# The last gate block: three transfers, two row tiles multiplied by a condition widened to tokens, and the second half's product, add and square in two parts

### Which function is being tuned?

```python
mod = jax.nn.silu(c) @ w_ada + b_ada          # gt2 is one of its six parts
...
f = jnp.square(jax.nn.relu(h @ w_ffn1[l])) @ w_ffn2[l]
x = x + gt2 * f
...
return rmsnorm(x, g_final)                    # x * rsqrt(mean(x * x) + EPS) * g
```

### Which lines change?

- The last block comes in three transfers: row tiles 4 and 5 together, then row tile 6, then row tile 7.
- GpSimd writes c_tok, which holds the condition of row tiles 6 and 7 repeated for each of the 128 tokens.
- Row tiles 4 and 5 of the second half go through the rows, the bias add and the spread as before. Row tiles 6 and 7 are multiplied with c_tok and added onto the spread gate in PSUM, so that they need no bias add and no spread.
- The spread of the first half stands ahead of block 2's matmuls, and the add of the first half ahead of the second bias add.
- The second half's product, add and square are cut in two parts of 256 columns.

```diff
 
 THIN_FROM, UNDER_WAY = 24, 3
 HALVES = 4
+
+DIRECT = 2
 
 DVE_TILES = AT - 2
 POOL_TILE, ACT_TILE = AT - 2, AT - 1
...
 
 FIRST, SECOND_BANK = slice(0, BANK), slice(BANK, D)
 
+LAST_ADDS = (slice(0, BANK), slice(BANK, BANK + GW), slice(BANK + GW, D))
+
 GATED = ("out_ab", ("ffn", 0), "out_c", ("ffn", 1))
 XN_OF = {n: i for i, n in enumerate((N_X, N_HALO, N_CONV, N_FFN0, N_ODD, N_FFN1))}
 
...
         gates = sb("gates", [P, 2, D])
         gate_rows = sb("gate_rows", [P, 2, GW])
         gate_bias = sb("gate_bias", [P, 4, GW])
+        c_tok = sb("c_tok", [P, DIRECT, P])
         broad = sb("broad", [P, 3, D])
         ws_t = sb("ws_t", [P, HEADS, P])
         w_pool = sb("w_pool", [P, AT, P])
...
         var_ready, std_ready, xn_ready = sem("var_ready"), sem("std_ready"), sem("xn_ready")
         gate_rows_ready, gate_half = sem("gate_rows_ready"), sem("gate_half")
         late_full, late_rows, late_gate = sem("late_full"), sem("late_rows"), sem("late_gate")
-        late_second, sum_copied = sem("late_second"), sem("sum_copied")
+        late_direct = [sem(f"late_direct{i}") for i in range(DIRECT)]
+        c_tok_ready, sum_copied = sem("c_tok_ready"), sem("sum_copied")
         halo_made, half_used, x_added = sem("halo_made"), sem("half_used"), sem("x_added")
         scaled = sem("scaled")
         added_ready, rstd_ready = sem("added_ready"), sem("rstd_ready")
...
 
             n = len(ORDER) - 1
             slot_free(n)
-            for half, landed in enumerate((raw_full[n % RING], late_second)):
-                cols = slice(half * D, (half + 1) * D)
+            for lo, hi, landed in ((0, 2, raw_full[n % RING]), (2, 3, late_direct[0]), (3, 4, late_direct[1])):
+                cols = slice(lo * BANK, hi * BANK)
                 sp.dma_start(raw[:, n % RING, cols], I["stream"][n, :, cols]).then_inc(landed, 16)
             sp.wait_ge(out_ready[0], 1)
             sp.dma_start(O["y"][:, FIRST], xn[:, FIRST]).then_inc(y_stored, 16)
...
                 g.tensor_scalar(pool_diag[:, tap % POOL_DIAGS, :], ident, vec[:, w:w + 1], None, ALU.mult)\
                     .then_inc(pool_diag_ready, 1)
 
+            pool.wait_ge(c_silu, 1)
+            for i in range(DIRECT):
+                for c, lo, hi in LIVE:
+                    k = KT - DIRECT + i
+                    own.step(g.tensor_copy(c_tok[:, i, lo:hi], cT[:, k, c:c + 1].broadcast_to([P, hi - lo])))
+            own.after()
+            pool.sem_inc(c_tok_ready, 1)
+
             pool.wait_ge(tok_ready, 4)
             g.dma_start(O["state"][0:LOADED, :], hist[0:LOADED, :]).then_inc(state_stored, 16)
             g.dma_start(O["state"][LOADED:LOADED + TAIL, :], hist[P - TAIL:P, :]).then_inc(state_stored, 16)
...
                 for name in ("late_gate", "late_gate_2", "late_gate_3"):
                     take(name)
 
-                def rows(n, k, half, src, width, first=False):
+                def rows(n, k, half, src, width, first=False, stop=False):
                     for grp in range(GROUPS):
                         at_ = src + grp * width
                         mm = nc.tensor.matmul(out[32 * grp:32 * grp + 32, half, 0:P], cT[:, k, :],
-                                              raw[:, n % RING, at_:at_ + P], start=first, stop=(k == KT - 1),
+                                              raw[:, n % RING, at_:at_ + P], start=first, stop=(stop or k == KT - 1),
                                               skip_group_check=True)
                     return mm
 
-                def spread(half):
+                def spread(half, last):
 
                     pe.wait_ge(late_rows, half + 1)
                     for grp in range(GROUPS):
                         part = slice(32 * grp, 32 * grp + 32)
                         mm = nc.tensor.matmul(late_gates[:, grp, half * P:(half + 1) * P], sel[part, :],
-                                              gate_rows[part, 1, half * P:(half + 1) * P], start=True, stop=True,
+                                              gate_rows[part, 1, half * P:(half + 1) * P], start=True, stop=last,
                                               skip_group_check=True)
-                    mm.then_inc(late_gate, 1)
+                    if last:
+                        mm.then_inc(late_gate, 1)
+
+                def direct(n, i, signal):
+
+                    pe.wait_ge(late_direct[i], 16)
+                    for grp in range(GROUPS):
+                        src = (2 + i) * BANK + grp * P
+                        mm = nc.tensor.matmul(late_gates[:, grp, P:2 * P], c_tok[:, i, :], raw[:, n % RING, src:src + P],
+                                              start=False, stop=(i == DIRECT - 1), skip_group_check=True)
+                        if signal and grp % 2:
+                            mm.then_inc(late_gate, 1)
 
                 n = BLOCK_OF[("late", 0)]
                 raw_landed(pe, n)
...
                 for kk in range(4):
                     mm = rows(n, 4 + kk, 0, kk * BANK, P)
                 mm.then_inc(late_full, 1)
+                spread(0, True)
                 n = BLOCK_OF[("late", 2)]
                 raw_landed(pe, n)
                 for kk in range(2):
-                    rows(n, 4 + kk, 1, kk * BANK, P)
-                spread(0)
-                pe.wait_ge(late_second, 16)
-                for kk in range(2, 4):
-                    mm = rows(n, 4 + kk, 1, kk * BANK, P)
+                    mm = rows(n, 4 + kk, 1, kk * BANK, P, stop=(kk == 1))
                 mm.then_inc(late_full, 1)
-                spread(1)
+                spread(1, False)
+                pe.wait_ge(c_tok_ready, 1)
+                direct(n, 0, False)
+                direct(n, 1, True)
 
             def product(name, out, k0, act, first, last, signal=True):
 
...
             full(act, ("ffn", 1))
             sc.activation(xn[:, SECOND_BANK], sum_[:, SECOND_BANK], ACT.Copy).then_inc(sum_copied, 1)
 
-            squares, with_eps = [stat[:, N_FINAL, i:i + 1] for i in (14, 17)], stat[:, N_FINAL, 18:19]
-            for b in range(2):
+            squares, with_eps = [stat[:, N_FINAL, i:i + 1] for i in (12, 13, 14)], [stat[:, N_FINAL, i:i + 1] for i in (17, 18)]
+            for b, cols in enumerate(LAST_ADDS):
 
                 act.wait_ge(x_added, 2 * len(GATED) - 1 + b)
-                cols = slice(b * BANK, (b + 1) * BANK)
                 own.step(sc.activation(xn[:, cols], x[:, cols], ACT.Square, scale=D ** -0.5, accum_out=squares[b]))
                 own.after()
-                if b == 0:
-                    own.step(sc.activation(with_eps, squares[0], ACT.Identity, bias=eps[:, :]))
+                if b < len(LAST_ADDS) - 1:
+                    own.step(sc.activation(with_eps[b], squares[b], ACT.Identity, bias=with_eps[0] if b else eps[:, :]))
             own.after()
-            sc.activation(stat[:, N_FINAL, 15:16], squares[1], ACT.Sqrt, bias=with_eps).then_inc(added_ready, 1)
+            sc.activation(stat[:, N_FINAL, 15:16], squares[2], ACT.Sqrt, bias=with_eps[1]).then_inc(added_ready, 1)
             act.wait_ge(rstd_ready, 1)
             act.wait_ge(scaled, 1)
             sc.activation(xn[:, SECOND_BANK], u[:, SECOND_BANK], ACT.Copy, scale=stat[:, N_FINAL, 16:17]).then_inc(out_ready[1], 1)
...
                     dv.tensor_tensor(gate_rows[:, 1, cols], at("late")[:, half, 0:P], gate_rows[:, 1, cols], ALU.add)\
                       .then_inc(late_rows, 1)
 
-                def product(half, cols):
+                def product(i, half, lo, hi):
+                    cols = LAST_ADDS[i]
                     dve.wait_ge(sum_copied, half + 1)
-                    dve.wait_ge(late_gate, half + 1)
-                    own.step(dv.tensor_tensor(xn[:, cols].rearrange("p (g n) -> p g n", g=GROUPS),
-                                              late_gates[:, :, half * P:(half + 1) * P],
-                                              xn[:, cols].rearrange("p (g n) -> p g n", g=GROUPS), ALU.mult))
+                    dve.wait_ge(late_gate, i + 1)
+                    own.step(dv.tensor_tensor(xn[:, cols].rearrange("p (g n) -> p g n", n=P),
+                                              late_gates[:, lo:hi, half * P:(half + 1) * P],
+                                              xn[:, cols].rearrange("p (g n) -> p g n", n=P), ALU.mult))
                     own.after()
 
                 rows(0)
-                product(0, FIRST)
+                product(0, 0, 0, GROUPS)
+                add(LAST_ADDS[0])
                 rows(1)
-                add(FIRST)
-                product(1, SECOND_BANK)
-                add(SECOND_BANK)
+                product(1, 1, 0, 2)
+                add(LAST_ADDS[1])
+                product(2, 1, 2, GROUPS)
+                add(LAST_ADDS[2])
 
             def ffn_lo(layer, lo, hi):
 
...
             ffn(1)
 
             late_gated_add()
-            dve.wait_ge(x_added, 2 * len(GATED))
+            dve.wait_ge(x_added, 2 * len(GATED) + 1)
```

### Where does the old version spend its time?

How to read it: one execution, slowest core, us unless ns; L and a number is a source line. 1 busy time by engine, 2 the same in 40 slices (tenths; PEclk the granted TensorE clock), 3 DMA queues, 4 the chain that set the end, 5 groups by cost and what they waited for, 6 DMA issues and landing times.

```text
span 441.1 us, 7305 instructions; the slowest of 8 cores (439.2 to 441.1 us)
## 1 busy us (share of the span) xinstructions
PE 366.1 (83%) x2321; PEld 268.2 (61%) x2321; DVE 296.5 (67%) x413; ACT 243.1 (55%) x300; POOL 34.3 (8%) x90
## 2 busy tenths in 40 slices
PE   1384999987666999989999978957929999999992
PEld 0132679855435777768776355744617878878771
DVE  0426678775416887787886546756767789798854
ACT  1104572663306788787874235516335997888842
POOL 8630007300000000000000000000000000000000
PEclk9985999999956999999999758969986999999998
DMA  7999999999999999999999999999999999999981
GB/s 199 325 341 322 352 337 336 347 318 334 343 340 338 341 343 343 336 341 342 342 334 345 331 340 338 345 342 330 332 340 349 342 341 344 337 328 338 345 306 52
DMA packets 20847, 144.20 MB, mean 327 GB/s; under 512 B 2381, under 2 KB 2637, under 8 KB 3785
## 3 DMA queue, kind: packets, MB, share of 16 engines
q1 hardware_dynamic: 20442, 142.82, 95.7%
q0 software_dynamic: 224, 0.66, 0.4%
q10 hardware_dynamic: 144, 0.26, 0.2%
HBM read 142.54 MB, written 1.18 MB: 326 GB/s over the span
## 4 chain that ended last, share of the span: by engine, by line
DMA 84%; PE 6%; DVE 4%; issue 2%; SPq 2%; ACT 1%; DVEq 0%; ACTq 0%
DMA raw<-in_stream 84%; PE psum L611 4%; DVE w_lo L1033 2%; PE psum L626 1%; SPq L386 1%; ACT w_hi L814 1%; PE psum L534 0%; DVE h L1243 0%; SPq L392 0%; DVE xn L1178 0%; DVE ft_lo L1127 0%; PE psum L573 0%; ACT xn L1011 0%; ACT xn L1019 0%; DVE x L1143 0%
## 5 line engine op out<-in xcount | busy, mean ns | idle before, releaser
L1033 DVE TENSOR_TENSOR w_lo<-raw,w_hi 128x1024 fp32r<-128x1024 f32 x172 | 202.6, 1221 | 56.8 <-ACT w_hi L814 52.1
L814 ACT ACTIVATE w_hi<-raw 128x1024 fp32r<-128x1024 f32 x172 | 175.1, 1054 | 93.6 <-DMA raw<-in_stream 69.9
L611 PE MATMUL psum<-w_hi,h_hi 128*128 128x512 f32 x248 | 103.6, 418 | 28.4 <-DVE w_lo L1033 28.1
L611 PE MATMUL psum<-w_lo,h_hi 128*128 128x512 f32 x248 | 100.6, 405 | 0.0
L611 PE MATMUL psum<-w_hi,h_lo 128*128 128x512 f32 x248 | 100.3, 404 | 0.0
L534 PE MATMUL psum<-raw,cT 128*32 128x256 f32 x720 | 54.5, 443 | 28.8 <-DMA raw<-in_stream 28.8
L611 PEld LDWEIGHTS psum<-w_hi,h_hi 128*128 128x128 f32 x248 | 49.1, 198 | 47.8 <-issue 38.0
L534 PEld LDWEIGHTS psum<-raw,cT 128*32 128x32 f32 x720 | 23.7, 121 | 55.4 <-issue 47.1
L611 PEld LDWEIGHTS psum<-w_hi,h_lo 128*128 128x128 f32 x248 | 48.8, 197 | 11.0
L611 PEld LDWEIGHTS psum<-w_lo,h_hi 128*128 128x128 f32 x248 | 49.1, 198 | 9.7
L611 PE MATMUL psum<-w_hi,ft_hi 128*128 128x512 f32 x96 | 38.7, 403 | 3.5 <-DVE w_lo L1033 3.5
(11 more groups left out here) (137 smaller groups left out, 270.6 us busy)
## 6 DMA issues: line engine op xcount, KB each, us to landing
raw<-in_stream SPq DMA_DIRECT2D x133, 1024.0 KB, 9.3
raw<-in_stream SPq DMA_DIRECT2D x2, 512.0 KB, 8.8
x<-in_x SPq DMA_DIRECT2D x1, 512.0 KB, 8.9
ws_t<-in_ws_t SPq DMA_DIRECT2D x1, 512.0 KB, 26.7
w_pool<-in_w_pool SPq DMA_DIRECT2D x1, 256.0 KB, 23.1
out_y<-xn SPq DMA_DIRECT2D x1, 256.0 KB, 2.4
out_y<-xn ACTq DMA_DIRECT2D x1, 256.0 KB, 2.7
slot<-in_slot SPq DMA_DIRECT2D x1, 197.0 KB, 34.2
```

Source lines behind the costliest of these rows:

```text
L611: mm = nc.tensor.matmul(out[:, b, :], act[a][:, k0 + kk, :], w[c][:, piece * BANK:(piece + 1) * BANK], start=(first and kk == 0 and i == 0 ...
L814: sc.activation(w_hi[:, (2 * s + half) % HALVES, :], raw[:, n % RING, half * D:(half + 1) * D], ACT.Copy)\
L1033: dv.tensor_tensor(w_lo[:, buf, :], raw[:, n % RING, half * D:(half + 1) * D], w_hi[:, buf, :].bitcast(F32), ALU.subtract).then_inc(lo_rea ...
```

### How fast was the old version?

| | |
|---|---|
| time, median of 3 runs | 442.77 us |
| span of the profiled execution, slowest core | 441.1 us |
| time of the profiled execution itself | not listed apart; the runs took 442.77, 454.84 and 442.71 us |
| spans of the 8 cores | 439.2 to 441.1 us |
| busy: PE, DVE, ACT, POOL | 83%, 67%, 55%, 8% |
| chain that ended last | DMA 84%, PE 6%, DVE 4% |
| the last large stretch of transfers in the chain | 422.23 to 430.63 us |
| granted TensorE clock, 430.7 to 433.8 us | 1.00 |
| granted TensorE clock, 433.8 to 441.1 us | 0.70 |
| last scaling of the output on ScalarE starts | 437.17 us |

### What was expected?

Bound by the weight stream up to 430.63 us, then by a chain on TensorE, VectorE and ScalarE; +1.45 us (first product), +0.4 us (halves) and -0.25 us (square) gave +1.6 us: 444.4 us, range 443.1 to 445.6 us.

### Did it help?

Run time went up by 0.75%.

| | before | after |
|---|---|---|
| median | 442.77 us | 445.95 us |
| range | 442.39 to 454.84 us, 5 runs | 445.71 to 446.74 us, 5 runs |
| ratio, 95% interval | | 1.0075 [1.0064, 1.0085] |
| span of the profiled run, slowest core | 441.1 us (core 1) | 444.1 us (core 6) |
| spans of the 8 cores | 439.2 to 441.1 us | 440.8 to 444.1 us |

The kernel became 3.2 us slower. One run of the kernel before, at 454.84 us, was in the chip's slower state; the ratio leaves it out. The shift of the chain from DMA to PE comes from which core the page shows: on core 6 the share of DMA is 53% before and 56% after. Before, the slowest core (1) waited for its last transfers. After, core 6 had all of them in time. So two cores that wait for no transfer are compared: core 6 in both traces, whose late matmuls start at 428.39 us before and at 428.29 us after.

The account below looks back on a forecast made before the run.

Parts of the forecast that it names:

- The step that failed: Direct matmuls behind the second spread: eight full 128x128 ones, priced at the convolution's pace, one start every 0.22 us.
- The six direct matmuls ahead of the first product: Behind the second spread: six take 1.3 us, so the first quarter's product starts at about 435.35 us, +1.45 us.
- The second bias add: On VectorE, behind the first half's add: starts at about 433.15 us, 0.3 us later than before.
- The 0.3 us by which the first product was to come earlier: First half's product starts at about 431.65 us, since its spread no longer stands behind eight rows matmuls.
- The two halves: Last products and adds: two of each on 256 columns, some 0.43 us each, end 0.4 us later behind their start.
- the shorter square: Last square at the kernel's end: covers half the columns, -0.25 us.
- The cut transfer: Last transfer, ahead of the last rows matmul: cutting it removes at most the 0.17 us wait.
- The strongest way to "not slower": Direct matmuls overlap spread and transfers, half a microsecond seen, shorter square pays: 442.8 us; within 2% got 0.97.

### Why was the prediction wrong?

The time before was 442.77 us, the prediction 444.4 us (443.1 to 445.6 us), the measured time 445.95 us. Slower was right, and so was its place, the last stretch behind the weight stream. The size was off by a factor of two: +1.6 us was said, +3.2 us came. In what follows, the bias add is VectorE's on the gate rows, the spread is the matmul with the 0/1 matrix behind it, and the direct matmuls are the eight of full width with the widened condition.

The main cause: the change puts eight full-width fp32 matmuls on the chain that ends the kernel, in place of narrow ones that use 32 columns each, and lets TensorE pause for 1.4 us ahead of them, after which it runs them at half clock on half of the cores. With the narrow matmuls put back alone, and all the rest of the change kept, the kernel was 1.0013 times [0.9998, 1.0028] the time of the kernel before, where the whole change gave 1.0075 and, on another chip, 1.0051. The filled pause below shows the half clock apart from the rest. From the first late matmul to the last scaling, on cores that wait for no transfer, the traces give this account:

| | us |
|---|---|
| kernel before | 8.35 |
| order of VectorE's work and the halves (full change but narrow matmuls) | 8.97 |
| the full-width matmuls, granted clock 1.00 | 10.52 |
| the same, granted clock 0.50 | 11.84 |

Point by point:

- **The step that failed: the direct matmuls were priced at the pace of the convolution, 0.22 us each, and that pace was read at full clock.** Behind the pause the granted clock fell to 0.50 on four of eight cores, and the wait for the first product (a quarter of the output columns) took 2.57 us on one of them and 2.88 us on three, instead of 1.55 us: up to 1.33 us that the sum did not hold. With the pause filled by five matmuls whose result nobody reads, the direct ones ran at 1.00 on all eight cores, in two profiled runs; on one chip this made the kernel 0.8 us faster than the change itself (95% interval 0.2 to 1.4 us). What the half clock adds to the time is less than 1.33 us, since the kernel ends with its slowest core. In the profiled run the slowest core at full clock ended at 443.2 us and the slowest of all at 444.1 us. By this, of the 3.0 us that the span grew, 0.9 us are the clock's and 2.1 us would have come without it; that is worked out from one run. Added to the 442.77 us before, those 2.1 us give about 444.9 us, which is still within the range. So the clock is the term that took the time out of it, and the smaller misses below make up the rest. Why the clock fell on these four cores and not on the others stays open. The 0.70 that the page before gives for 433.8 to 441.1 us would not have told it: on its core 1 the clock was at 1.00 where the new matmuls were to run and fell later. On core 2 of the same run, behind its last spread, it was already at 0.50:

```profile
core 1: us, PE busy (x) PEld busy (x) DVE busy (x) ACT busy (x) POOL busy (x), PEclk, DMA share, GB/s
433.80:435.90 2.10, 0.00 (x0) 0.00 (x0) 1.72 (x3) 1.43 (x4) 0.00 (x0) 1.00 0.03 8
core 2: us, PE busy (x) PEld busy (x) DVE busy (x) ACT busy (x) POOL busy (x), PEclk, DMA share, GB/s
433.80:435.70 1.90, 0.00 (x0) 0.00 (x0) 1.31 (x2) 1.18 (x4) 0.00 (x0) 0.50 0.00 0
```

- **The six direct matmuls ahead of the first product were said to take 1.3 us** and start 0.35 us behind the spread. At full clock they started 0.43 us behind it, and the product followed 1.71 us after their start, where 1.4 us was said. The records come at the pace that was read; the end of the last matmul had not been counted. This is 0.4 us.
- **The second bias add was said to be 0.3 us later.** It was 0.54 us later. The 0.3 us by which the first product was to come earlier were not there. That gain had been read from a core that waited for its last transfers, whose spread stood 0.62 us behind the bias add; on a core that didn't wait it stood 0.44 us behind, before and after alike. With the bias add put back ahead of the first half's add, the 0.54 us came back in the trace.
- **The two halves were said to cost 0.4 us and the shorter square to give back 0.25 us.** From the product's start to the last scaling it was 3.26 us and is 3.38 us: +0.12 us, as said (+0.15).
- **The cut transfer was said to bring at most 0.17 us.** The core before that waited this long isn't the one that sets the end after. No run here has the cut alone, so its own worth stays open. With all of the change but the direct matmuls the ratio was 1.0013, or 0.6 us, and the tail of a core that waits for no transfer grew by 0.62 us; that leaves no gain of the cut to be seen.
- **The strongest way to "not slower"** was that the full-width matmuls overlap with the spread and their transfers, down to half a microsecond. They don't: at full clock they added 1.55 us.

Two things go into the 1.55 us, the width and the place, and no run has one without the other. On the width: the eight narrow matmuls of a row-tile pair add 0.43 us to a group (1.08 us for 32 records against 0.65 us for 16), some 0.054 us each; the records of the full-width ones start 0.22 us apart for each matmul, as in the convolution, four times as much. The Trainium skill, "TensorEngine Tiling (Array Packing)", section "Performance Considerations", has a left operand of 32 free columns as the case for four column tiles at once. The trace agrees, with 0.054 us against 0.22 us. Widening the condition to 128 tokens gives this factor of four away. On the place: the narrow matmuls stood ahead of the second bias add, where TensorE idled in any case, and the direct ones stand behind the second spread, where VectorE waits for them. With the same direct matmuls moved ahead of that spread, as early as the first half's product let them, the tail was 10.15 us instead of 10.52 us: the spread then came 1.08 us later, as 0.60 us of idle time was left ahead of them and they outlast the bias add. The change saved no link of the chain for its price: the bias add and the spread of the other two row tiles still had to come first.

### What carries over to other kernels?

A matmul that is moved onto the last chain is to be priced at the clock of the place where it will run, and with the pause that stands ahead of it; here half clock stood behind a pause of 1.39 us on four of eight cores, and behind one of 0.85 us on three. Work that skips a link (a bias add, a spread) for some of the data gained nothing here, since the rest of the data still passed through that link ahead of it. A slack read from a core that waits for a transfer is not there on the cores that don't: compare the tails of cores in the same situation.

### What did the runs show of the hardware?

- One program with one order of instructions has different lengths on the cores of one chip: in the profiled run of the change the first twelve records of the direct matmuls took 1.55 us on cores 0, 2, 4 and 7, 2.57 us on core 3 and 2.88 us on cores 1, 5 and 6, behind the same pause of 1.39 us. On core 6 the clock was still 1.00 in the pause and 0.98 in the spread behind it. In the second run of the change cores 0, 1, 2 and 5 were the lengthened ones.
- Matmuls whose result nobody reads can keep the clock up: with five in the pause, all eight cores in each of two profiled runs had the direct matmuls at full pace, where the change without them had half of its cores slowed in each of two. They have a price where the clock is already down: 2.18 us instead of 1.38 us, and a spread 1.1 us late.
